# Prompt states in two banks, ScalarE's order around them, and sample terms on GpSimd, in a two-layer mixer step

## The diff under test

The prompt states go to two banks of half 0 (2 and 3, two heads in each) in place of the tails of banks 4 to 7; TensorE waits for half 0 to be handed back before them, runs the first output group on banks 0 and 1, and waits for their eviction before banks 2 and 3. VectorE's head output no longer waits for that eviction, and the first outer products don't either. On ScalarE, `spread(0)` comes behind the Silu and the skip scaling ahead of the rounding of the Silu's result; the Tanh of the gate comes ahead of the prompt states' eviction; the first head's decay comes ahead of, the others behind, the rounding of the head output; and `spread(1)` comes ahead of unit U+10. VectorE's sample numerators (four instructions) and the two low parts become four GpSimd instructions, a product into a part of `kT` that is free by then, a sum, and two subtractions; VectorE's scaling of the convolution branch comes behind the first statistics of the heads.

```diff
             def mixer_prompt_state(l):
                 pe.wait_ge(S["vg_done"], l + 1)
+                pe.wait_ge(free[0], freed(20 * l + 3))
                 for h in range(H):
-                    o = ps[:, 4 + h, T:T + P + 1]
+                    o = ps[:, 2 + h // 2, (h % 2) * (P + 1):(h % 2 + 1) * (P + 1)]
...
                 if r == 0:
-                    pe.wait_ge(S["cp_out"], l + 1)
                     pe.wait_ge(S["yb_done"], l + 1)
...
-                group(20 * l + 4, nhi, nlo, (0,))
+                group(20 * l + 4, nhi, nlo, (0,), (0, 1))
+                pe.wait_ge(S["cp_out"], l + 1)
+                group(20 * l + 4, nhi, nlo, (0,), (2, 3))
                 sample_outers(l, 0, 4)
...
-                act.wait_ge(S["v1_ones"], l + 1)
+                act.wait_ge(S["pool_rows"], 2 * l + 1)
...
                 act.wait_ge(S["split_lo"], 2 * l + 1)
-                spread(0)
                 act.wait_ge(S["var_done"], l + 1)
...
                 last.then_inc(S["y_f32"], 1)
+                spread(0)
+                for h in range(H):
+                    last = act.activation(cb[:, h, :], cb[:, h, :], ACT.Copy, scale=B_(l, 6, h))
+                last.then_inc(S["sk_done"], 1)
                 act.wait_ge(used, U + 8)
                 act.wait_ge(S["y_f32"], l + 1)
                 act.activation(nhi[:, 0:2, :], ac[:, :, :], ACT.Copy).then_inc(S["y_hi"], 1)
-                for h in range(H):
-                    last = act.activation(cb[:, h, :], cb[:, h, :], ACT.Copy, scale=B_(l, 6, h))
-                last.then_inc(S["sk_done"], 1)
                 act.wait_ge(S["rg_done"], l + 1)
                 act.activation(nhi[:, 6:8, :], gg[:, :, :], ACT.Copy).then_inc(S["y_hi"], 1)
                 hi(U + 9)
+                act.wait_ge(free[0], freed(20 * l + 3))
+                act.activation(vT[:, :, :], vT[:, :, :], ACT.Tanh, scale=0.5).then_inc(S["sz_done"], 1)
                 act.wait_ge(S["cp_ps"], l + 1)
                 act.wait_ge(S["h_norm"], l + 1)
-                act.activation(Cp[:, :, :], ps[:, 4:8, T:T + P + 1], ACT.Copy).then_inc(S["cp_out"], 1)
-                act.wait_ge(free[0], freed(20 * l + 3))
-                act.activation(vT[:, :, :], vT[:, :, :], ACT.Tanh, scale=0.5).then_inc(S["sz_done"], 1)
+                act.activation(Cp[:, :, :].rearrange("p (b h) c -> p b (h c)", b=2), ps[:, 2:4, 0:2 * (P + 1)], ACT.Copy).then_inc(S["cp_out"], 1)
+                decay(0, (0,))
                 act.wait_ge(S["yb_done"], l + 1)
                 act.activation(nhi[:, 2:6, :], cb[:, :, :], ACT.Copy).then_inc(S["y_hi"], 1)
-                decay(0, (0, 1, 2, 3))
+                decay(0, (1, 2, 3))
+                spread(1)
                 hi(U + 10)
-                spread(1)
...
-                dve.wait_ge(S["v1_done"], 3 * (l + 1))
-                settle()
-                for h in range(H):
-                    step(dve.scalar_tensor_tensor(nq[:, h, :], v1[0:NB, 2, h, :], gk[:, 2, h:h + 1], nq[:, h, :], ALU.mult, ALU.add))
-                dve.wait_ge(S["split_hi"], 4 * l + 1)
-                dve.tensor_tensor(vs[32:32 + NB, :, 0:P + 1], v1[0:NB, 2, :, :], vs[0:NB, :, 0:P + 1].bitcast(F32), ALU.subtract).then_inc(S["split_lo"], 1)
-                dve.wait_ge(S["split_hi"], 4 * l + 2)
-                dve.tensor_tensor(ks[64:64 + NB, :], ktok[0:NB, 2, :], ks[0:NB, :].bitcast(F32), ALU.subtract).then_inc(S["split_lo"], 1)
-                dve.wait_ge(S["lna_ps"], 3 * (l + 1))
-                dve.tensor_tensor(ac[:, :, :], ac[:, :, :], ps[:, 2:4, 0:T], ALU.mult).then_inc(S["lna_done"], 1)
...
                 dve.wait_ge(S["num_ps"], l + 1)
+                dve.wait_ge(S["pool_rows"], 2 * (l + 1))
...
                         step(dve.bn_stats(st6[0:n, j, h, :], numerators(j, h)[:, 0:P]))
+                dve.wait_ge(S["lna_ps"], 3 * (l + 1))
+                dve.tensor_tensor(ac[:, :, :], ac[:, :, :], ps[:, 2:4, 0:T], ALU.mult).then_inc(S["lna_done"], 1)
...
                 dve.wait_ge(S["hT_ps"], l + 1)
-                dve.wait_ge(S["cp_out"], l + 1)
                 dve.wait_ge(S["sk_done"], l + 1)
...
-                pool.memset(v1[:, :, :, P:P + 1], 1.0).then_inc(S["v1_ones"], 1)
+                pool.memset(v1[:, :, :, P:P + 1], 1.0).then_inc(S["pool_rows"], 1)
...
+                pool.wait_ge(S["rg_dve"], l + 1)
+                pool.wait_ge(S["v1_done"], 3 * (l + 1))
+                pool.wait_ge(S["s_ps"], 4 * (l + 1))
+                pool.wait_ge(S["nq_out"], l + 1)
+                own_values = kT[0:NB, :, 0:P + 1]
+                factors = gk[:, 2, :].rearrange("p (h o) -> p h o", o=1).to_broadcast([NB, H, P + 1])
+                step(pool.tensor_tensor(own_values, v1[0:NB, 2, :, :], factors, ALU.mult))
+                settle()
+                pool.tensor_tensor(nq, nq, own_values, ALU.add).then_inc(S["pool_rows"], 1)
+                pool.wait_ge(S["split_hi"], 4 * l + 1)
+                pool.tensor_tensor(vs[32:32 + NB, :, 0:P + 1], v1[0:NB, 2, :, :], vs[0:NB, :, 0:P + 1].bitcast(F32), ALU.subtract).then_inc(S["split_lo"], 1)
+                pool.wait_ge(S["split_hi"], 4 * l + 2)
+                pool.tensor_tensor(ks[64:64 + NB, :], ktok[0:NB, 2, :], ks[0:NB, :].bitcast(F32), ALU.subtract).then_inc(S["split_lo"], 1)
```

More of the change, by code:

```diff
@@ L299, in build @@
             "pads", "mix_w", "ga_in", "sga_done", "apad_done", "gg_in", "gg_done", "sz_done",
-            "diag_b", "cb_ps", "cb_done", "xcv_done", "v1_ones", "conv_a_done",
+            "diag_b", "cb_ps", "cb_done", "xcv_done", "pool_rows", "conv_a_done",
             "fold_ps", "gw_done", "wk_scaled", "ri_ps", "ri_done", "rg_act", "rg_dve", "rg_sqrt", "rg_done",
```

## What the kernel has to compute

```python
num = einsum('btsh,bshd->bthd', s, v) + w_inter[..., None] * einsum('bthk,bhkv->bthv', q, C)
den = sum(s, axis=2) + w_inter * einsum('bthk,bhk->bth', q, n)
h = num / maximum(abs(den), exp(-m_t))[..., None]
C_new = decay[..., None, None] * C + einsum('bsh,bshk,bshv->bhkv', g, k, v)
n_new = decay[..., None] * n + einsum('bsh,bshk->bhk', g, k)
...
hb = head_layernorm(h, p['gn_b_g'][l]).reshape(bn, L, W_B)
b_out = sigmoid(zb) * (hb + p['skip_b'][l] * cb)
y = concatenate([a_out, b_out, c_out], axis=-1) @ p['w_out'][l]
```

## Baseline

| | |
|---|---|
| median of 3 runs | 881.05 us (879.17 to 882.08) |
| profiled execution | 880.61 us, span 878.8 us |
| mean granted TensorE clock | 0.994 |
| busy share TensorE, VectorE, ScalarE, GpSimd | 97%, 80%, 65%, 5% |
| TensorE in the chain that ended last | 84% of the span |
| mixer around the change, layer 0 / layer 1 | from about 83 to 135 us / 404 to 455 us of the span |

### Profiler output for the unedited kernel

The page is one execution under the profiler, slowest core; times in us unless marked ns, Lnnn a source line. Parts: engine busy times, 40 slices in busy tenths (PEclk is TensorE's granted clock), DMA queues, the critical chain, the costliest instruction groups (busy, mean ns, idle before and its releaser), DMA issues.

```text
span 878.8 us, 14115 instructions
## 1 busy us (share of the span) xinstructions
PE 851.0 (97%) x5418; PEld 760.8 (87%) x5418; DVE 704.9 (80%) x905; ACT 569.0 (65%) x673; POOL 47.7 (5%) x99
## 2 busy tenths in 40 slices
PE   9998989999999999998899999999999999999995
PEld 8987889999999999978897788878788888888783
DVE  6999868655665438999878988888888998888888
ACT  7648786433444337468746787786877778777863
POOL 2010104000000001010102000000000000000031
PEclk9999999999999999999999999999999999999999
DMA  9910338997355547510456999999999999999982
GB/s 355 419 74 1 109 127 307 406 421 276 120 204 188 196 166 299 214 50 1 157 193 220 336 373 404 407 386 392 364 410 348 401 348 404 359 387 381 375 304 75
DMA packets 40008, 240.74 MB, mean 274 GB/s; under 512 B 5032, under 2 KB 5384, under 8 KB 19328
## 3 DMA queue, kind: packets, MB, share of 16 engines
q1 hardware_dynamic: 32864, 209.09, 61.9%
q0 software_dynamic: 5936, 27.19, 8.2%
q10 hardware_dynamic: 1152, 3.69, 1.0%
HBM read 215.01 MB, written 25.51 MB: 274 GB/s over the span
## 4 chain that ended last, share of the span: by engine, by line
PE 84%; DVE 8%; ACT 5%; issue 2%; POOL 0%; DVEq 0%; ACTq 0%; POOLq 0%
PE ps L532 10%; PE ps L533 10%; PE ps L534 10%; PE ps L862 9%; PE ps L864 9%; PE ps L863 9%; PE ps L878 4%; PE ps L876 4%; PE ps L877 4%; PE ps L573 1%; PE ps L884 1%; ACT Cs L1179 1%; DVE xtok L1958 1%; PE ps L609 1%; ACT whi L991 1%
## 5 line engine op out<-in xcount | busy, mean ns | idle before, releaser
L1755 DVE TENSOR_TENSOR elow<-raw,whi 128x2048 fp32r<-128x2048 f32 (+1 forms) x126 | 261.7, 2109 | 29.6 <-ACT whi L1247 29.2
L1247 ACT ACTIVATE whi<-raw 128x2048 fp32r<-128x2048 f32 (+1 forms) x144 | 250.1, 1782 | 42.6 <-PE ps L878 19.3
L991 ACT ACTIVATE whi<-raw 128x2048 fp32r<-128x2048 f32 (+1 forms) x58 | 105.7, 1824 | 111.6 <-PE ps L534 111.6
L343 DVE TENSOR_TENSOR low<-raw,whi 128x2048 fp32r<-128x2048 f32 (+2 forms) x66 | 131.5, 1995 | 42.6 <-ACT whi L991 42.5
L532 PE MATMUL ps<-nhi,whi 128*128 128x264 f32 x528 | 152.5, 289 | 2.2 <-issue 1.8
L533 PE MATMUL ps<-nlo,whi 128*128 128x264 f32 x528 | 150.9, 286 | 0.0
L534 PE MATMUL ps<-nhi,low 128*128 128x264 f32 x528 | 150.4, 285 | 0.0
L862 PE MATMUL ps<-whi,ehi 128*128 128x512 f32 (+1 forms) x384 | 146.5, 382 | 0.8 <-DVE low L1755 0.3
L864 PE MATMUL ps<-whi,elo 128*128 128x512 f32 (+1 forms) x384 | 144.4, 376 | 0.0
L863 PE MATMUL ps<-elow,ehi 128*128 128x512 f32 (+1 forms) x336 | 126.1, 375 | 0.0
L532 PEld LDWEIGHTS ps<-nhi,whi 128*128 128x128 f32 x528 | 100.2, 190 | 3.8 <-issue 2.6
(11 more groups left out here) (411 smaller groups left out, 1446.2 us busy)
## 6 DMA issues: line engine op xcount, KB each, us to landing
raw<-in_w_experts SPq DMA_DIRECT2D x104, 1024.0 KB, 6.8
raw<-in_w_dense SPq DMA_DIRECT2D x53, 1024.0 KB, 5.5
raw<-in_w_experts SPq DMA_DIRECT2D x32, 768.0 KB, 6.9
xs<-zero POOLq DMA_DIRECT2D x5, 2560.0 KB, 34.1
Cs<-in_state_c POOLq DMA_DIRECT2D x2, 2064.0 KB, 11.2
out_new_s<-Cs POOLq DMA_DIRECT2D x2, 2064.0 KB, 9.1
raw<-in_w_dense SPq DMA_DIRECT2D x8, 512.0 KB, 3.6
raw<-in_w_experts SPq DMA_DIRECT2D x8, 512.0 KB, 6.4
```

The costliest lines, as they stand in the source:

```text
L343: return engine.tensor_tensor(low[:, u % NRAW, part], raw[:, u % NRAW, part], whi[:, u % NHI, part].bitcast(F32), ALU.subtract)
L991: act.activation(whi[:, u % NHI, 0:n], raw[:, u % NRAW, 0:n], ACT.Copy).then_inc(hi_done, 1)
L1247: act.activation(high_slot(odd, c)[:, 0:kt * w], raw[:, c % NRAW, 0:kt * w], ACT.Copy).then_inc(hi_done, 1)
L1755: dve.tensor_tensor(low_slot(it, odd, c)[:, part], raw[:, c % NRAW, part], high_slot(odd, c)[:, part].bitcast(F32), ALU.subtract).then_inc ...
```

## Expected

TensorE's projections bound both mixers, so only its waits could be won, with the second sample update limiting next: 2.4 us per layer, 4.8 us for two, plus 0.8 us of clock, 5.6 us off 881.05, hence 875.5 us (872.5 to 879.2).

## Measured

Slower: a run takes 0.67% more time than it did.

The changed kernel takes 886.31 us (885.53 to 887.69) against 880.97 us for the kernel before: a ratio of 1.0067, 95% interval 1.0048 to 1.0086. It is 5.3 us slower. The span of the profiled execution grew from 878.8 to 883.8 us, and the mean granted clock fell from 0.994 to 0.985.

What follows compares the result with a forecast made beforehand.

Steps and rivals of the forecast that it cites:

- GpSimd's two leading instructions: Before the head statistics in layer 0: even at twice VectorE's 0.69 us each, they end near 89.7 us.
- the sum: Both mixers: 2.4 us of TensorE waits per layer, 4.8 us for two, plus 0.8 us of clock, 5.6 us in all.
- the heads that I followed: Normalised heads, after 2.5 us leaves VectorE's chain: ready before TensorE finishes the slices ahead of the turn, saving 0.7 us.
- The named way to a slower kernel: GpSimd takes some 4 us per instruction, heads come about 3 us later per layer, more clock lost: about 884 us; slower 0.05.
- half of one fall in layer 1: Clock granted at 0.66 behind layer 1's 1.7 us wait costs 1.7 us; half, 0.8 us, counted as won.
- The waits to be won: TensorE's waits for late small products in both mixers: 0.7 and 1.7 us per layer, the only waits that can be won.
- The 1.7 us before the second outer products: TensorE's wait per layer for ScalarE's second spread; ScalarE reaches it early, so the 1.7 us go.
- the 0.7 us before the heads are turned back: TensorE's wait per layer for the normalised heads; they should be ready in time, so the 0.7 us go.
- a new wait for the second sample update: TensorE before the following output group: a new wait near 2 us; the update takes 3.20 us on VectorE.
- the head output starts: On VectorE: 1.92 us of idleness for the prompt states' eviction goes, and the output comes about 3 us earlier.
- the second sample update ends: On VectorE, ahead of the following output group: its end comes about 2.4 us earlier than before.

## Afterwards

### Why the prediction was wrong

The forecast was 875.5 us, 5.6 us faster; the kernel took 886.31 us, 5.3 us slower than before.

- **The main cause.** GpSimd's four instructions run beside a VectorE chain with two operands in on-chip memory (a product, a small product, two scans, a small sum), and the two hold each other up. The chain took 5.8 us in place of 2.1 us in each layer. The layer norm's reciprocals stand behind it, TensorE's next matmuls wait for them, 7.1 us over both layers against 0.6 us before, and behind these waits TensorE ran at a granted clock of 0.50 for some 5 to 7 us in each layer. Four such GpSimd sums on scratch, added to the kernel before with nothing waiting for them, cost 12 us (893.0 us); twelve memsets, longer in all (6.97 against 5.66 us), cost nothing (880.75 us). The Trainium skill, in "SBUF — State Buffer", section "Who interferes with whom", says that a VectorE instruction with two inputs in that memory contends with a GpSimd instruction that reads it, not with one that only writes. The same section of the Trainium skill calls the port pair that the two engines share an exclusive lock. The trace agrees: with the memsets a 128x16 sum took 0.15 us, beside GpSimd's subtraction 1.16 us, ending 0.03 us behind it.
- **The step that failed.** The prediction priced GpSimd's two leading instructions by themselves ("even at twice VectorE's duration ... they end near 89.7 us") and let VectorE's own instructions keep their lengths. The price of the two was nearly right: 1.38 us each at most by the forecast, 1.15 and 1.53 us measured, and they ended at 90.5 us. What they and the two subtractions did to VectorE's neighbours was in no term of the sum; nor were the reciprocals, which stand on the way to TensorE ahead of the heads that I followed.
- **The named way to a slower kernel.** It had GpSimd's instructions at 4 us each, delaying the heads, for about 884 us. They took at most 1.54 us, so that this time comes near the measured one is luck: the road was the reciprocals. With these taken ahead of the scans, and GpSimd's work left as it was, the time fell to 880.25 us.
- **The clock.** The sum counted 0.8 us back, as half of one fall in layer 1. That fall went, and two new ones came. With 10 matmuls whose result nothing reads put into the long wait the clock stayed at 1.00 behind it and the time was 882.24 us: the falls cost about 4.1 us. This is most of the 5.3 us by which the kernel is slower, since TensorE's waits add up to as much as before (19.0 us against 19.1 us over the span): the long wait took back what was won in the others, and the clock came on top.
- **The waits to be won.** The 1.7 us before the second outer products and the 0.7 us before the heads are turned back did go, and a new wait for the second sample update came, 1.3 us in each layer where I had put 2 us. These gains are real, but not enough by themselves: with the order and banks alone, VectorE's work left where it was, the time was 879.7 us, 1.3 us faster, since the heads then stay late (1.6 us of wait) and the new wait takes 3.7 us over both layers. GpSimd's part alone, in the old order, took 892.7 us, 11.7 us more than before; on top of the new order it costs 6.6 us. Why it costs less there was not examined.
- **What the forecast is worth without the contention.** With the numerators back on VectorE and GpSimd's two subtractions released only when VectorE takes its statistics, the new order took 876.0 us. That is 10.3 us less than the changed kernel. In the waits before the layer norm's return it has 1.1 us against 7.1 us; those 6.0 us and the 4.1 us of clock make 10.1 us, and its other waits differ by 0.5 us in all. The terms of the sum come out here: counted from the first product of the chain in layer 0, the head output starts 3.1 us earlier than before the change (forecast: about 3 us), the second sample update ends 2.4 us earlier (forecast: 2.4 us), and the new wait is 1.8 us in each layer (forecast: near 2 us). That 876.0 us is also near the forecast's 875.5 us is not a test of the change as it was made, since VectorE keeps the numerators here.

What stays open: why the clock also fell in some profiles behind the earlier 1.3 us wait of the numerators, in layer 0 of the changed kernel (0.50 from 90 to 92 us) and in layer 1 of the kernel before (0.50 from 408 to 410 us), and not in others. No run was made on it. The Trainium skill, "TensorE: Matmul & The Clock Gate", section "What's actually happening", says that the gate's count runs free of the kernel, and that one kernel starts with different numbers of slow matmuls from run to run. Whether that is why one wait is followed by half clock and another isn't, no run here shows.

### What to carry to other kernels

Before work moves to GpSimd, look at what VectorE does in those microseconds: in these traces an instruction with two operands in on-chip memory waits for a GpSimd instruction that reads two there, however small it is (0.15 us became 1.16 us), while statistics, products with an operand in the accumulators, and memsets on GpSimd go side by side. Follow every result that leaves the delayed chain, not only the one the change aims at, and release moved work at a stage with one-input instructions: the same two subtractions cost 3 us more when released 2 us earlier (879.1 against 876.0 us). A wait won on TensorE can be lost twice, since the clock behind a new wait has a price of its own: here 7.1 us of wait and about 4.1 us of half clock.

### What the runs showed that I had not expected

- The contention goes both ways: GpSimd's subtraction of 8x516 took 1.18 us beside the statistics and 1.54 us beside VectorE's scans. The Trainium skill, "GPSIMD Engine Reference", section "2.1 Instruction dispatch", gives about 2.5 cycles per element as the floor for two inputs; at the 1.2 GHz of its section "1. Specifications" that is an estimate of 1.08 us for 516 elements, near the 1.18 us.
- VectorE's scans and its `scalar_tensor_tensor` are held up like `tensor_tensor`: two scans went from 1.26 to 2.20 us, four numerators from 1.13 to 3.13 us.
- A plain fp32 matmul of 248 columns took 0.42 us (two instructions in the trace), where the projections' matmuls of 264 columns on rounded operands (fp32r) follow each other every 0.12 us at full clock.
